# Running means of a pooled mixer on GpSimd in place of a band product on TensorE, and one more projection ahead of the turns of q and k

## The diff under test

The constant band matrix becomes a row of shares, 1 over the number of tokens in the window. pu is now projected transposed (channels on partitions, tokens along the row), and ScalarE copies it into a buffer with eight zeros at either end. GpSimd adds shifted copies of it (2, 4, 8, 16 tokens), multiplies by the shares and subtracts the row itself; TensorE's product with the band matrix and the four copies behind it are gone. GpSimd also multiplies the rotation tables by the norm weights, once a layer, so VectorE no longer multiplies q and k by them. EARLY goes from 7 to 8: kc's first half (unit 7) is projected ahead of the turns, and the turns come before the pooled products.

```diff
-EARLY = 7
+EARLY = 8
 # plan of the PSUM banks
     project(IN2[3:EARLY])
-    for g in range(4):
-        p.tile(f"diff{g}")
+    for n in ("qturn0", "qturn1", "kturn"):
+        p.tile(n)
     for g in range(4):
         p.tile(f"pool{g}")
-    for n in ("qturn0", "qturn1", "kturn"):
-        p.tile(n)
+    p.at += 4
     p.attention("a", lambda: project(IN2[EARLY:11]))
 # TensorE
                 for n in IN2[3:EARLY]:
-                    (split_project_T if n[0:2] == "qc" else split_project)(n)
-
-                read("pu0", "pu1")
-                pe.wait_ge(bands_in, 16)
-                for g in range(4):
-                    b = take(f"diff{g}")
-                    for st in range(TT):
-                        last = pe.matmul(b[:, 0:T], pu[:, st, g * P:g * P + P], bands[:, st, g, :], start=(st == 0),
-                                         stop=(st == TT - 1))
-                    tile(last)
-                (the products with w_pool, now behind the turns)
+                    split_project_T(n)
                 pe.wait_ge(rope_ready, seen(rope_ready))
...
                 tile(last)
+                pe.wait_ge(params_in, 16 * PARAMS_IN * (l + 1))
+                pe.wait_ge(windows_done, 2 * (l + 1))
+                for g in range(4):
+                    tile(pe.matmul(take(f"pool{g}")[:, 0:T], wpool[:, g, :], diffT[:, g, :], start=True, stop=True))
 # VectorE
-                (the products of q and k with the norm weights, then take_low(l, 6))
+                take_low(l, 6, 7)
+                dve.wait_ge(angles_ready, l + 1)
                 (the rotation, now for q and for k apart, with cos_g and sin_g)
...
-                take_low(l, 7, 8)
+                take_low(l, 8)
                 keep_scores("a", lambda tt, h: zeros)
                 normalise(lambda: take_low(l, 9))
 # ScalarE
-                for u in (5, 6):
+                for u in range(5, EARLY):
                     take_high(l, u + 2)
                     projections([IN2[u]], views)
-                for g in range(4):
-                    copy(f"diff{g}", diffT[:, g, :], width=T)
+                for i in range(2):
+                    copy(f"qturn{i}", qTa[:, 2 * i:2 * i + 2, :], scale=QK_SCALE)
+                copy("kturn", kTa)
                 (the four copies of the pooled products, with pool_scale)
-                (the copies of the turns)
                 exps(lambda: take_high(l, EARLY + 2))
 # GpSimd
+                pool.wait_ge(params_in, 16 * PARAMS_IN * (l + 1))
+                (six products of the rotation tables with the norm weights)
+                last.then_inc(angles_ready, 1)
...
+                for i in range(2):
+                    pool.wait_ge(*emptied_l(f"pu{i}", l))
+                    source = padded[:, 2 * i:2 * i + 2, :]
+                    for step in range(2 * i + 2):
+                        w, to = WINDOWS[step], (pair_sums, other_sums)[step % 2]
+                        here = slice(max(step - 2 * i, 0), 2)
+                        n = T + 16 - w + 1
+                        own(pool.tensor_tensor(to[:, here, 0:n], source[:, here, 0:n], source[:, here, w // 2:w // 2 + n], ALU.add))
+                        if step >= 2 * i:
+                            own(pool.tensor_tensor(diffT[:, step, :], to[:, step - 2 * i, 8 - w // 2:8 - w // 2 + T],
+                                                   shares[:, step, :], ALU.mult))
+                        source = to
+                    pool.tensor_tensor(diffT[:, 2 * i:2 * i + 2, :], diffT[:, 2 * i:2 * i + 2, :],
+                                       windowed[:, 2 * i:2 * i + 2, :], ALU.subtract).then_inc(windows_done, 1)
                 pool.wait_ge(unit_done_l, l * N_UNITS + EARLY)
```

More of the change, by code:

```diff
@@ L87, in shape_tables @@
     t = np.arange(T)
-    bands = []
-    for st in range(TT):
[L90 to L95, removed]
+    shares = []
+    for w in WINDOWS:
+        lo, hi = np.clip(t - w // 2, 0, T), np.clip(t + w - w // 2, 0, T)
+        shares.append(np.float32(1.0) / (hi - lo).astype(np.float32))
+    parts["shares"] = np.tile(np.concatenate([*shares, np.zeros(4 * T, np.float32)])[None, :], (P, 1))
     freqs = np.float32(10000.0) ** (-np.arange(0, 32, 2, dtype=np.float32) / np.float32(32))
@@ L156, in first_slots @@
 def first_slots():
-    at_bands, at_qkv, at_side, at_htok, at_tables, at_tables_2, at_probs, at_values = range(RING, RING + 8)
+    at_shares, at_qkv, at_side, at_htok, at_tables, at_tables_2, at_probs, at_values = range(RING, RING + 8)
     order = [*range(FIRST_OUT_1 + 2), *OUT_1[2:], *range(FIRST_OUT_1 + 2, LAST_OUT_1)]
@@ L162, in first_slots @@
     slots.update({u: (u - 10) % RING for u in range(10, 26)})
-    slots.update({26: at_bands, 27: at_qkv, 28: at_side, 29: at_htok, 30: 4, 31: 5, 32: 0, 33: 1, 38: 2, 39: 3,
-                  34: 4, 35: 5, 36: at_bands, 37: at_side})
+    slots.update({26: at_shares, 27: at_qkv, 28: at_side, 29: at_htok, 30: 4, 31: 5, 32: 0, 33: 1, 38: 2, 39: 3,
+                  34: 4, 35: 5, 36: at_shares, 37: at_side})
     turns, held_by, holds = {}, {}, {}
@@ L450, in build @@
         ident, ones = const("ident"), const("ones")
-        causal, bands = by_tile(const("causal")), const("bands").rearrange("p (s g t) -> p s g t", s=TT, g=4)
+        causal, shares = by_tile(const("causal")), const("shares")[:, 0:4 * T].rearrange("p (g t) -> p g t", g=4)
         eps, meansq, root, rstd, halves = little(1), little(TT), little(TT), little(TT), little(4)
@@ L471, in build @@
         hT1_hi, mix_lo = (gated_lo_rest_t[:, 0:KC * T].rearrange("p (k t) -> p k t", k=KC) for _ in range(2))
-        bands_from, bands_n = table_at["bands"]
-        hT1_lo = consts_r[:, bands_from:bands_from + bands_n].rearrange("p (k t) -> p k t", k=KC)
+        shares_from, shares_n = table_at["shares"]
+        hT1_lo = consts_r[:, shares_from:shares_from + shares_n].rearrange("p (k t) -> p k t", k=KC)
         mix_hi = hT_hi_t[:, :].rearrange("p (k t) -> p k t", k=KC)
@@ L533, in build @@
         in_block = mixT_t[:, 0:n_ranks * 2 * (BLOCKS + 1)].rearrange("p (r b) -> p r b", r=n_ranks)
-        staged_at = [probs_t[:, 0:UNIT], probs_t[:, UNIT:2 * UNIT], hT_t[:, :], const("bands"), staged_qkv, side[:, :]]
+        staged_at = [probs_t[:, 0:UNIT], probs_t[:, UNIT:2 * UNIT], hT_t[:, :], const("shares"), staged_qkv, side[:, :]]
         assert len(staged_at) == STAGED and all(a.shape[1] == UNIT for a in staged_at)
@@ L552, in build @@
         qTa, kTa, va2 = q4(1280), qkv[:, 2304:2816].rearrange("p (g t) -> p g t", g=A_KV), v2(2816, P)
-        pu = vc = v2(3072)
+        vc = v2(3072)
         qTc, kTc = q4(4096), q4(5120)
@@ L560, in build @@
         diffT = scratch(7552, 1024).rearrange("p (c t) -> p c t", c=4)
+        padded = htok_t[:, 0:4 * (T + 16)].rearrange("p (g t) -> p g t", g=4)
+        windowed = padded[:, :, 8:8 + T]
+        pair_sums, other_sums = (a.rearrange("p (g t) -> p g t", g=2) for a in (
+            htok_t[:, 4 * (T + 16):6 * (T + 16)], qkv[:, 3072:3072 + 2 * (T + 16)]))
+        cos_g, sin_g = (scratch(6528 + 256 * i, 256).rearrange("p (i t d) -> p i t d", i=2, t=TT) for i in range(2))
         qksq = scratch(8576, 1280).rearrange("p (t n) -> p t n", t=TT)
@@ L613, in build @@
         landed_staged = [sem(f"landed_staged{s}") for s in range(STAGED)]
-        bands_in, pick_ready = sem("bands_in"), sem("pick_ready")
+        shares_in, pick_ready = sem("shares_in"), sem("pick_ready")
         landed_l = [sem(f"landed_l{s}") for s in range(RING_L)]
@@ L641, in build @@
         conv_in, conv_ready, gelu_ready = sem("conv_in"), sem("conv_ready"), sem("gelu_ready")
+        windows_done, angles_ready = sem("windows_done"), sem("angles_ready")
         out_done, cond_in, bdown_in, neighbours_out = (sem(n) for n in ("out_done", "cond_in", "bdown_in", "neighbours_out"))
@@ L708, in first_unit @@
                 return unit_at(s)
-            return (const("bands"), qkv[:, 0:UNIT], side[:, :], htok_t[:, :], unit_at(8), unit_at(9), probs_t[:, 0:UNIT],
+            return (const("shares"), qkv[:, 0:UNIT], side[:, :], htok_t[:, :], unit_at(8), unit_at(9), probs_t[:, 0:UNIT],
                     qkv[:, 4096:4096 + UNIT])[s - RING]
@@ L1363, in _ @@
                 for n in IN2[3:EARLY]:
-                    (split_project_T if n[0:2] == "qc" else split_project)(n)
-                read("pu0", "pu1")
-                pe.wait_ge(bands_in, 16)
-                for g in range(4):
-                    b = take(f"diff{g}")
-                    for st in range(TT):
-                        last = pe.matmul(b[:, 0:T], pu[:, st, g * P:g * P + P], bands[:, st, g, :], start=(st == 0),
-                                         stop=(st == TT - 1))
-                    tile(last)
-                pe.wait_ge(params_in, 16 * PARAMS_IN * (l + 1))
-                for g in range(4):
-                    b = take(f"pool{g}")
-                    read(f"diff{g}")
```

(58 more changed lines are left out.)

## The program it belongs to

```python
proj = rmsnorm(x, norm_mix_pre[l]) @ w_in[l]
qa, ka, va, pu, qc, kc, vc, gl = split(proj)
# branch a: 8 query heads, 2 key heads, head width 64
q = rope_2d(rmsnorm(qa, gq)) * 64 ** -0.5
k = rope_2d(rmsnorm(ka, gk))
ya = softmax(q @ k.T) @ va
# branch b: for each group g of 128 columns, window w in (2, 4, 8, 16)
lo, hi = clip(t - w // 2, 0, 256), clip(t + w - w // 2, 0, 256)
mean = (cumsum(pu)[hi] - cumsum(pu)[lo]) / (hi - lo)
yb = concat((mean - pu) @ w_pool[g]) * pool_scale
# branch c: neighbourhood attention on qc, kc, vc with a bias
# the three are gated, summed, projected; then a gated MLP with a convolution
```

## Where the time went without the edit

| | us |
|---|---|
| median of 3 runs | 2021.14 (2019.9 to 2021.53) |
| the profiled execution's span | 2015.7 |
| TensorE matmul busy in it | 1915.7 (95%) |
| VectorE, ScalarE, GpSimd busy | 886.9, 722.0, 587.7 |
| mean GpSimd operation of two inputs, 128x512, in the layers' MLP | 1.41 |
| GpSimd operation of two inputs, 128x256, the mask of branch c | 1.21 |
| first layer: first pooled copy out of PSUM ends | 1203.8 |

### Its profile

The page is one execution under the profiler, slowest core; times in us unless marked ns, Lnnn a source line. Parts: engine busy times, 40 slices in busy tenths (PEclk is TensorE's granted clock), DMA queues, the critical chain, the costliest instruction groups (busy, mean ns, idle before and its releaser), DMA issues.

```text
span 2015.7 us, 28031 instructions
## 1 busy us (share of the span) xinstructions
PE 1915.7 (95%) x10572; PEld 1178.9 (58%) x10573; DVE 886.9 (44%) x1400; ACT 722.0 (36%) x1190; POOL 587.7 (29%) x624
## 2 busy tenths in 40 slices
PE   5997999989999999999999989999999999999998
PEld 3975333323333333333333279888888898898887
DVE  2646211212111212111222166658797575577983
ACT  3552111111111111111111156655665456646662
POOL 2321544433424443254534304000332030001340
PEclk8998999999999999999999989999999999999999
DMA  9999899998998999999999955445456464563553
GB/s 356 321 378 404 345 422 422 422 422 355 421 422 330 422 422 422 358 419 422 422 422 422 415 175 197 145 155 190 157 188 209 153 201 136 166 209 127 190 198 112
DMA packets 186557, 608.39 MB, mean 302 GB/s; under 512 B 10504, under 2 KB 115236, under 8 KB 133512
## 3 DMA queue, kind: packets, MB, share of 16 engines
q1 hardware_dynamic: 180976, 585.14, 75.6%
q0 software_dynamic: 5280, 22.00, 3.1%
q10 hardware_dynamic: 224, 0.19, 0.0%
HBM read 606.22 MB, written 9.26 MB: 305 GB/s over the span
## 4 chain that ended last, share of the span: by engine, by line
PE 71%; DMA 18%; DVE 5%; ACT 2%; SPq 2%; issue 1%; POOL 0%; DVEq 0%
PE bank L931 21%; PE bank L1318 15%; PE bank L969 11%; PE bank L1343 8%; DMA ring<-in_w_down 7%; PE bank L971 5%; DMA ring<-in_w_gate_up 4%; DMA side<-in_w_gate_up 3%; PE bank L1270 2%; DMA consts<-in_w_gate_up 2%; PE bank L1283 1%; DMA probs<-in_w_in 1%; PE bank L1040 1%; SPq L765 1%; DMA qkv<-in_w_gate_up 1%
## 5 line engine op out<-in xcount | busy, mean ns | idle before, releaser
L1318 PE MATMUL bank<-ring,qkv 128*64 128x512 f32 x2240 | 494.3, 595 | 24.9 <-DMA ring<-in_w_gate_up 19.4
L1318 PEld LDWEIGHTS bank<-ring,qkv 128*64 128x64 f32 x2240 | 155.3, 137 | 345.7 <-issue 294.1
L1802 DVE TENSOR_TENSOR split<-ring,split 128x2048 fp32r<-128x2048 f32 x104 | 249.4, 2398 | 115.4 <-ACT split L2243 115.2
L969 PE MATMUL bank<-hT_both,split 128*128 128x512 f32 x800 | 281.3, 396 | 0.4 <-DVE split L1802 0.4
L1343 PE MATMUL bank<-ring,qkv 128*64 128x512 f32 x1120 | 252.9, 597 | 7.0 <-DMA ring<-in_w_down 6.5
L2243 ACT ACTIVATE split<-ring 128x2048 fp32r<-128x2048 f32 x104 | 199.2, 1916 | 131.3 <-PE bank L931 126.2
L971 PE MATMUL bank<-hT_both,split 128*128 128x256 f32 x800 | 224.2, 280 | 0.0
L1790 DVE SCALAR_TENSOR_TENSOR out_halves<-bank,small,out_halves 64x512 fp32r<-64x512 f32 x70 | 52.5, 750 | 347.8 <-ACT out_halves L2226 347.3
L2215 ACT ACTIVATE qkv<-qkv 128x512 f32<-128x512 f32 x35 | 22.1, 631 | 499.7 <-DVE qkv L1776 499.7
L1776 DVE TENSOR_SCALAR qkv<-bank 128x512 f32<-128x512 f32 x35 | 24.2, 692 | 401.7 <-PE bank L1318 401.7
L2559 POOL TENSOR_TENSOR gated_hi<-probs 128x512 fp32r<-128x512 f32 x22 | 31.0, 1411 | 491.9 <-ACT probs L2388 491.9
(11 more groups left out here) (382 smaller groups left out, 3070.9 us busy)
## 6 DMA issues: line engine op xcount, KB each, us to landing
ring<-in_w_down SPq DMA_DIRECT2D x150, 1024.0 KB, 18.0
ring<-in_w_gate_up SPq DMA_DIRECT2D x70, 1024.0 KB, 19.2
probs<-in_w_gate_up SPq DMA_DIRECT2D x62, 1024.0 KB, 19.4
ring<-in_w_in SPq DMA_DIRECT2D x56, 1024.0 KB, 5.4
ring<-in_w_up SPq DMA_DIRECT2D x44, 1024.0 KB, 5.1
qkv<-in_w_gate_up SPq DMA_DIRECT2D x31, 1024.0 KB, 22.8
consts<-in_w_gate_up SPq DMA_DIRECT2D x31, 1024.0 KB, 21.8
side<-in_w_gate_up SPq DMA_DIRECT2D x31, 1024.0 KB, 24.7
```

The source lines that it names most:

```text
L969: pe.matmul(b[:, :].rearrange("p (h t) -> p h t", h=2), w_high[:, k, rows], hT_both[:, :, k, :], start=(k == 0), stop=False, skip_group_ch ...
L1318: last = pe.matmul(hidden[q][CAP * j:CAP * j + CAP, :], xgT[:, k % 4, k // 4, :], unit_at(k)[:, c:c + 512], start=False, stop=(k == KC - 1 ...
L1802: dve.tensor_tensor(low, unit_at(u % RING_L), high.bitcast(F32), ALU.subtract).then_inc(low_done, 1)
```

## Timing with the edit

The kernel needs nearly the same time, 0.35% more.

The changed kernel takes 2027.35 us (median of 5, 2025.35 to 2028.15) against 2020.62 us for the kernel before (median of 5): 6.7 us slower, a ratio of 1.0035 with a 95% interval of 1.0024 to 1.0047. The forecast was 2023.2 us.

The account below looks back on a forecast made before the run. TensorE was taken to bound both layers; a gain of 2.5 us and a loss of 3.6 us a layer net 1.1 us slower, 2.2 us in all: 2023.2 us, range 2018.5 to 2027.

Parts of the forecast that it names:

- up to the first projection behind the scores: From the last early projection's end to the first projection behind the scores: 11.8 us before, forecast gain 2.5 us a layer.
- from there to the scores of branch c: Behind the scores, TensorE was to wait for low halves of units 9 and 10: forecast loss 3.6 us a layer.
- the wait for the low half: Behind the scores, TensorE waits about 3.1 us for unit 9's low half; unit 10's adds some 0.5.
- The sign of the change: Whole kernel: net 1.1 us a layer slower, 2.2 us in all, called no change by the bound (same 0.68).
- the step in which the rotation ended 1.4 us before TensorE wanted it: Before the turns of q and k: VectorE's shorter rotation was to end some 1.4 us ahead of them.
- ScalarE setting it: Ahead of the scores, ScalarE's split, emptying and copies set the pace: scores near 4.7 us, next projection near 9.3.
- the way to a slower time: GpSimd a third slower beside VectorE, means some 3 us late in each layer: 2029 us; chance of slower 0.22.
- thirteen operations and some 17 us: GpSimd's window operations, 1.2 to 1.4 us each, from 1203.8 to near 1222, before pooled products want them near 1226.

## Looking back

### Why the prediction was wrong

**The main cause.** Every weight unit is split into a high half (ScalarE) and a low half (VectorE) before TensorE can project with it. The change moved one projection ahead of the scores, so unit 9, the third projection behind the scores before, became the second. VectorE still formed its low half behind the first softmax normalisation, and TensorE waited 3.5 us for it in each layer. With that half alone formed ahead of the scores (and the next one between the normalisations) the kernel took 2016.59 us, 0.9995 of the kernel before (0.9982 to 1.0008), where the change as made stood at 1.0035: the whole loss went. And with the extra projection moved ahead in the kernel before, and nothing else of the change, the same wait of 3.46 us appeared and the time rose by 0.64%.

The prediction had this wait, and yet forecast a loss of 2.2 us in all where 6.7 were measured, 0.35 us above its range. The profiled executions show which terms were off. The table gives what each part of a layer lost against the kernel before (from start to start in the timeline, with 5.76 us for the projection that changed sides, a quarter of the four that take 23.04 us before):

| part of a layer, us lost | forecast | second layer | first layer |
|---|---|---|---|
| up to the first projection behind the scores | -2.5 | -1.5 | +0.5 |
| from there to the scores of branch c | +3.6 | +4.1 | +6.0 |
| both | +1.1 | +2.6 | +6.5 |

**Right: the wait for the low half.** The prediction worked it out from the normalisation's end and the length of one low half: 3.1 us for unit 9 and 0.5 for unit 10. The trace shows 3.46 and 0.20 us in the second layer; the low half of unit 9 took 2.81 us and not 2.3 to 2.5. With that half moved ahead the second part lost nothing in either layer. The sign of the change was right, too.

**Wrong: the step in which the rotation ended 1.4 us before TensorE wanted it.** It ended 2.5 us after. The prediction showed no row for this term, and in the kernel before GpSimd did nothing while VectorE rotated. Beside GpSimd's window sums the product of 1024 columns took 2.09 us and the four of 256 took 4.16; with the sums left out the same products took 1.22 and 1.42, the rotation ended 1.6 us before the turns, and TensorE did not wait for it. The stretch from the last early projection to the first projection behind the scores was then 2.9 us shorter than before in both layers, where the forecast had 2.5 with ScalarE setting it; beside the sums it was 1.5 shorter in the second layer and, with the lower clock on top, 0.5 longer in the first. The prediction named the contention of the two engines as the way to a slower time, but with the wrong loser: GpSimd's means were done at 1222.8, long before the pooled products at 1228.2, and VectorE paid. VectorE also stood idle for 3.40 us ahead of the low half of unit 7, which it forms before it rotates; a kernel that rotates first was not run.

That GpSimd's means ended near the forecast 1222 was in part luck. The prediction had thirteen operations and some 17 us, which from 1203.8 gives 1220.8; there are twelve, of 0.64 to 3.00 us each, and they took 19.5 us. Its way to 2029 us does not add up either: a third of 17 us is 5.7, of which 4 were spare, so the means would have been 1.7 us late and not 3.

The Trainium skill, "SBUF — State Buffer", section "Who interferes with whom", states that a VectorE instruction with two SBUF inputs contends with a GpSimd instruction that reads SBUF. This case's trace agrees: the rotation products have two SBUF inputs and took 2.09 us beside GpSimd's sums and 1.22 without them, the four smaller ones 4.16 and 1.42.

**Wrong: a wait priced at its own length.** The prediction had no term for TensorE's clock behind the new waits. In the first layer the granted clock fell from 1.00 to 0.50, the lower of its two levels, soon after a wait of 2.46 us and again during the one of 3.47 us (0.73 on average from 1242.40 to 1245.20). The pooled products took 2.80 us instead of 1.89, and the two projections behind the second wait 14.05 instead of 11.68. The stretch from the pooled projections to the scores of the third branch grew by 6.5 us in the first layer and by 2.6 in the second, where the clock stayed at 1.00: the difference, 3.9 us, is what the clock cost in the profiled run. The two layers of the profile lost 9.1 us where 2.2 were forecast: 3.9 of the rest by the clock, some 2 by the late rotation and 1 by the wait behind the scores, which cost 4.1 us a layer at full clock and not 3.6.

The Trainium skill, "TensorE: Matmul & The Clock Gate", section "What's actually happening", states two levels of the clock, 1.2 and 2.4 GHz, and that a throttled TensorE is released by activity. The rows agree on the levels: 0.50 and 1.00, with values between them only in stretches in which it changed. They agree on the release, too: the clock rose again (0.74 from 1250 to 1251 us, then 1.00) while TensorE worked without a gap.

**The order change and the GpSimd work belong together.** With the extra projection put back behind the scores, and all else of the change kept, TensorE waited 8.15 us for the rotation in each layer and the time was 0.61% above the kernel before. (VectorE still formed the low half of that projection ahead of the rotation, so this is not the least that the GpSimd work can cost.) The projection ahead hides most of that wait; what was missing was to move the low half of unit 9 with it.

### What to carry to other kernels

When a unit of work moves ahead of a stage, list everything that was placed relative to that stage (here, a low half formed between two normalisations) and check when each is due in the new order. Price an operation by a row in which the engines that will run beside it are busy: VectorE's products with two SBUF inputs took up to 2.9 times as long (4.16 against 1.42 us) beside GpSimd. A new wait on a TensorE that was running without gaps can cost more than its length: 3.9 us came on top of waits of 2.46 and 3.47 us in one layer, by the lower clock, and nothing in the other.

### What the runs showed of the hardware that was not expected

- The same wait does not always bring the clock down. Behind the wait of 2.46 us for the rotation the granted clock was 0.50 in the first layer of the changed kernel and 1.00 in the second; behind the waits of 3.47 and 3.46 us for the low half likewise. Why the two layers differ stays open. In the kernel before with only the extra projection ahead, the wait of 3.46 us brought it down in both layers, and the two projections behind it took 14.08 and 13.26 us instead of 11.68.
- The contention of VectorE and GpSimd goes both ways: in the changed kernel an addition of 542 columns on GpSimd took 2.62 us at 1203.24, most of it while VectorE formed a low half, and the same shape took 1.09 us at 1212.57, while VectorE was idle.
